# A decoder block on 8 cores: weights no longer held back at two stage changes, two sums in one instruction, x read back set by set

### Which function is being tuned?

```python
h = rmsnorm(x, norm_w[l])
proj = jnp.einsum('bsd,de->bse', h, w_in[l])
u_p, z_p, u_c, b_c, c_c, z_c, g_logit = jnp.split(proj, SPLIT_POINTS, axis=-1)
y_pool = causal_multiscale_pool(u_p, pool_w[l], pool_scale[l]) * jax.nn.silu(z_p)
y_conv = causal_gated_shortconv(u_c, b_c, c_c, conv_w[l], conv_b[l]) * jax.nn.silu(z_c)
ys = jnp.stack([y_pool, y_conv], axis=2)
br = jnp.einsum('bsnc,ncd->bsnd', ys, w_branch[l])
gates = jax.nn.sigmoid(g_logit.reshape(b, s, N_BRANCHES, d) + gate_b[l])
merged = jnp.sum(gates * br, axis=2)
x = x + jnp.einsum('bsd,de->bse', merged, w_out[l])
return rmsnorm(x, final_norm_w)          # after the one layer
```

### What does the change do?

The three waits that hold weights back are taken out. The sums M5 = a11 + a12 and M2 = a21 + a22 of a normalized pair become one instruction of twice the size, so that its semaphore counts 4 for a pair and not 5. The read of x + product back waits, for each third of the twelve blocks, for the last product on the set of tiles that it overwrites, and not for the end of all products.

```diff
-                    t.wait_ge(h_sums, 16 * 5)
+                    t.wait_ge(h_sums, 16 * 4)
...
-                add(tile(p, M5), a11, a12).then_inc(h_sums, 1)
-                add(tile(p, M2), a21, a22).then_inc(h_sums, 1)
+
+                add(TILES[:, p, M5:M2 + 1:M2 - M5], H[:, 0:T].rearrange("q (h c) -> q h c", h=2),
+                    H[:, T:2 * T].rearrange("q (h c) -> q h c", h=2)).then_inc(h_sums, 1)
...
-            s.wait_ge(pe_prod, NT * NG)
             for n in range(12):
+                s.wait_ge(pe_prod, NT * (NG - 1) + (M1, M7, M6)[n // 4] + 1)
                 s.dma_start(out=final_half(n, 0).rearrange("q (c b) e -> q c b e", c=2), in_=halves(xn_d[n])[:, 0]).then_inc(
                     x_in[n], 16)
...
             for g in range(2, NG + 2):
-
-                if g == NA + 2:
-                    p.wait_ge(lo_in[NT - 1], 16)
-                elif g == NA + 4:
-                    p.wait_ge(hi_in[NT - 1], 16)
-                elif g == NB + 1:
-                    p.wait_ge(gate_in[GATE_PLACE[31]], gate_loaded(31))
                 for which in RAW_ORDER:
                     weights_in(g, which)
```

More of the change, by code:

```diff
@@ L228, in tile @@
         def tile(p, t):
+            if t is None:
+                return TILES[:, p]
             return BIGb[:, (p * NT + t) * TH:(p * NT + t + 1) * TH]
         def stg(t):
+            if t is None:
+                return STG[:, :].rearrange("q (t c) -> q t c", t=NT)
             return STG[:, t * TH:(t + 1) * TH]
@@ L563, in scalar_program @@
             a.wait_ge(h_copied, 16 * 2)
-            a.wait_ge(h_sums, 16 * 5)
+            a.wait_ge(h_sums, 16 * 4)
             a.wait_ge(pe_first, 16)
@@ L1054, in vector_program @@
                     v.wait_ge(h_copied, 2 * (p - 1))
-                    v.wait_ge(h_sums, 5 * (p - 1))
+                    v.wait_ge(h_sums, 4 * (p - 1))
                     v.wait_ge(pe_first, p - 1)
```

### What did one profiled run look like?

One profiled execution on the slowest core, in us unless ns is written; L12 is line 12 of the kernel. 1 busy time (PEld: TensorE's weight loads), 2 busy tenths in 40 slices (PEclk: granted clock), 3 DMA queues, 4 the chain that ended last, 5 costly groups with the idle time before them and its releaser, 6 DMA issues.

```text
span 2997.4 us, 39569 instructions; the slowest of 8 cores (2987.9 to 2997.4 us)
## 1 busy us (share of the span) xinstructions
PE 2823.8 (94%) x14314; PEld 1288.3 (43%) x14314; DVE 1766.7 (59%) x2451; ACT 483.0 (16%) x723; POOL 285.4 (10%) x544
## 2 busy tenths in 40 slices
PE   6799999999999999999999999999879999599993
PEld 2344444444444444444444444444334444244441
DVE  5864455645565545745543443436689998466557
ACT  5421111011111111011111111112111111111110
POOL 0000000000000000000000000011111111000000
PEclk9999999999999999999999999999989999899996
DMA  9655655565565555464566666669989999777789
GB/s 261 126 103 97 111 97 92 97 121 86 95 103 89 109 96 98 78 123 85 97 125 128 133 133 131 131 118 222 192 210 208 209 220 197 177 180 173 177 210 320
DMA packets 175707, 431.55 MB, mean 144 GB/s; under 512 B 12448, under 2 KB 85024, under 8 KB 163488
## 3 DMA queue, kind: packets, MB, share of 16 engines
q0 software_dynamic: 77760, 237.01, 49.1%
q1 hardware_dynamic: 97760, 192.02, 19.3%
HBM read 578.54 MB, written 87.43 MB: 222 GB/s over the span
## 4 chain that ended last, share of the span: by engine, by line
PE 86%; DVE 5%; DMA 4%; SPq 3%; issue 2%; ACT 0%; DVEq 0%; another core or an unknown queue 0%; POOL 0%; ACTq 0%; POOLq 0%
PE ps L364 83%; DMA BIG<-x 2%; SPq L1305 2%; DVE PL L1059 1%; DVE BIG L678 1%; PE ps L451 1%; PE ps L383 1%; DMA PW<-gate_hold 1%; DVE BIG L1157 1%; PE ps L459 1%; PE ps L359 0%; DVE BIG L681 0%; DMA WR<-wo 0%; DVE STG L678 0%; DMA WR<-wbr 0%
## 5 line engine op out<-in xcount | busy, mean ns | idle before, releaser
L364 PE MATMUL ps<-BIG,WR 128*128 128x512 bf16 x11872 | 2615.5, 380 | 65.4 <-DVE WR L681 48.0
L364 PEld LDWEIGHTS ps<-BIG,WR 128*128 128x128 bf16 x11872 | 1158.1, 98 | 1477.1 <-issue 86.4
L678 DVE TENSOR_TENSOR WR<-WR 128x2048 bf16<-128x2048 bf16 (+1 forms) x384 | 388.6, 1034 | 47.9 <-PE ps L359 44.4
L678 DVE TENSOR_TENSOR BIG<-ps,SV 128x512 f32<-128x512 f32 x288 | 191.8, 686 | 325.7 <-PE ps L364 310.0
L1371 POOL DMA_DIRECT2D WR<-win x316 | 166.7, 530 | 1769.5 <-PE ps L364 1680.0
L681 DVE TENSOR_TENSOR WR<-WR 128x2048 bf16<-128x2048 bf16 (+1 forms) x259 | 267.7, 1034 | 20.4 <-DMA WR<-wo 13.4
L359 PE MATMUL ps<-hh,WR 128*128 128x16 bf16 x1536 | 261.8, 170 | 2.4 <-ACT PL L569 2.4
L636 ACT ACTIVATE SV<-ps 128x512 f32<-128x512 f32 x128 | 76.5, 598 | 1109.5 <-PE ps L364 1011.9
L778 DVE TENSOR_TENSOR SV<-SV,ps 128x512 f32<-128x512 f32 x128 | 87.6, 685 | 253.7 <-ACT SV L660 253.5
L660 ACT ACTIVATE SV<-ps 128x512 f32<-128x512 f32 x128 | 76.4, 597 | 686.4 <-PE ps L364 686.4
L786 DVE TENSOR_TENSOR SV<-SV,ps 128x512 f32<-128x512 f32 x128 | 87.5, 684 | 161.5 <-PE ps L364 161.5
(11 more groups left out here) (100 smaller groups left out, 901.8 us busy)
## 6 DMA issues: line engine op xcount, KB each, us to landing
WR<-win POOLq DMA_DIRECT2D x292, 512.0 KB, 6.5
WR<-wbr POOLq DMA_DIRECT2D x128, 256.0 KB, 9.6
BIG<-x SPq DMA_DIRECT2D x26, 1024.0 KB, 26.0
WR<-wo POOLq DMA_DIRECT2D x52, 512.0 KB, 9.7
gate_hold<-BIG SPq DMA_DIRECT2D x22, 1024.0 KB, 4.0
BIG<-gate_hold SPq DMA_DIRECT2D x15, 1024.0 KB, 14.4
ys_hold<-STG SPq DMA_DIRECT2D x16, 896.0 KB, 18.1
BIG<-ys_hold SPq DMA_DIRECT2D x14, 1024.0 KB, 19.2
```

Of the source, the lines that this page charges most:

```text
L364: ins = t.matmul(bank(g, name)[:, 0:TH], w[:, k * 128:(k + 1) * 128], operand(g, m, k), start=fresh and k == 0, stop=k == K - 1, skip_grou ...
L678: return v.tensor_tensor(out=out, in0=in0, in1=in1, op=ALU.add)
```

### How long did it take before?

| what | value |
|---|---|
| median of 3 runs | 3003.19 us (2997.36 to 3344.25) |
| profiled execution, its time | 2998.93 us |
| profiled execution, span of the slowest core | 2997.4 us |
| TensorE busy (matmul) | 2823.8 us, 94% |
| VectorE busy | 1766.7 us, 59% |
| ScalarE busy | 483.0 us, 16% |
| chain that ended last, share of TensorE | 86% |
| chain, shares of VectorE, DMA, SyncE's queue | 5%, 4%, 3% |

### Faster or slower?

Run time stayed within half a per cent, down by 0.35%.

The kernel after takes 2987.5 us as the median of 6 runs (2982.77 to 2991.11), against 3000.28 us before. The ratio is 0.9965, with a 95% interval of 0.9955 to 0.9975, so about 10.5 us are gained. Runs in which some cores ran at a visibly lower clock are left out of all ratios and of the times of the experiments, but not of the median of 3000.28 us, which is why the two medians lie 12.8 us apart. The profiled execution took 2991.11 us, with a span of 2989.6 us.

A forecast was written before the change was run, and what follows sets the result against it. TensorE was taken to bound the kernel nearly everywhere, standing still for data at the two stage changes. The terms 13 + 3 - 4 + 3 + 1 = 16 us less gave 2987 us from 3003, with a range of 2964 to 3014 us.

The forecast's parts named there:

- 12 us were expected at the first change: First of two stage changes where TensorE waits for data: 13 us from the gate load, 3 of clock, 4 lost on tiles.
- 3 us at the second: Second stage change, chain through tile loads and a load of x: 3 us gained from changed order of bytes.
- the tiles come later and take some 4 us back: First stage change: weights sent early compete with the tile loads, which costs some 4 us.
- 13 us for a shorter gate load: First stage change: without the burst of held weights the 25.60 us gate load halves, giving 13 us.
- 3 us of clock: First stage change: 3 us expected from TensorE's granted clock, 0.85 from 2130 to 2190 us before.
- the bytes ahead of it in the queues stay the same, only their order changes: I count 3 us: Second stage change: bytes queued ahead of the 20.64 us load of x stay equal; their new order gives 3 us.
- the strongest way to the other side: Both stage changes: early weights slow the tiles, TensorE waits 10 to 15 us longer at each, gate load stays slow; 3028 us.
- The small parts: Reading x back earlier, at the end, gives nothing; the merged sum, replacing two of 0.38 us sixteen times, gives 1 us.

### Why was the prediction right in its sum and wrong in its parts?

**The main cause.** The gain comes from one of the three holds, that of the output weights until the last gate has landed. With it alone taken out, the kernel ran at 0.9952 (0.9933 to 0.9972) of the time before, as fast as with the whole change (0.9965). It cost time because of the order of the transfers. Held back, 12 weight loads left in one go at 2502.93 us on the slowest core:

```profile
2502.93 6.45 POOL L1371 DMA_DIRECT2D WR<-wo  x12 [31.31 <-DMA BIG<-gate_hold]
```

That is 6 us after SyncE had begun with its seven loads of upper tiles, whose issue took 62.9 us. The load of x that the third group of the output stage adds to stands behind those seven in the same queue; it was issued at 2563.22, landed 20.64 us later, and TensorE stood still for 18.9 us (17 to 19 on all cores). Without the hold the weights leave group by group from 2473 to 2503 us, and eight of the twelve are issued before the seven loads begin (2493). The first issue and one of the last in the kernel after:

```profile
2473.12 1.06 POOL L1376 DMA_DIRECT2D WR<-wo  x2 [6.38 <-PE ps L368]
...
2497.30 1.05 POOL L1376 DMA_DIRECT2D WR<-wo  x2 [6.38 <-PE ps L368]
```

Over the cores the seven then took 30.1 to 62.0 us to issue, where they had taken 59.8 to 63.3, and VectorE's wait for x fell from 33 to 35 us to between 1 and 24. The waits for upper tiles (6 to 9 us) all but went too, and waits of 4 to 22 us for the last gate came in their place. The core of the last two rows is the one on which the seven still took 62.0 us and nothing was won; its weights left group by group too, and why it fared worse is not shown.

That the hold acts through this load is shown by a kernel that kept all holds and only moved the load of x ahead of the last four of the seven: TensorE's wait for x was gone on all cores, and it ran at 0.9955 (0.9937 to 0.9973). With the same load moved and the holds out as well, the kernel ran at 0.9938 (0.9916 to 0.9961), which the intervals don't tell apart.

**The sum was right by luck:** 16 us less and 2987 us were forecast, and 10.5 us and 2987.5 were measured (with three more runs the median of before is 3 us lower than the one forecast from). Two errors cancel: 12 us were expected at the first change, where nothing was won, and 3 us at the second, where the mean core won 11.6.

**The first change: the step "the tiles come later and take some 4 us back" was wrong.** 13 us for a shorter gate load and 3 us of clock were counted against these 4. With the two holds of this change alone taken out, the time did not change (0.9995, 0.9982 to 1.0007). The stretch of the gate load, from the first to the sixth store of merged tiles, became 11.3 us shorter, close to the 13, but that of the tile loads ahead of it 10.4 us longer, and not 4. The trace of before shows the transfer engines busy for 0.98 of the time from 2090 to 2130 us, so there was hardly any idle time to take these weights. The clock gave nothing: 0.83 was granted from 2130 to 2190 us after, 0.85 before. TensorE still stops around there: 9.5 us behind the gate load and, in five waits, 14.3 us for tiles. The median of a tile load (from ys_hold, KB each, us from issue to landing) rose once weight loads went beside it, before and then after:

```profile
BIG<-ys_hold SPq DMA_DIRECT2D x14, 1024.0 KB, 19.2
```

```profile
BIG<-ys_hold SPq DMA_DIRECT2D x14, 1024.0 KB, 24.8
```

With only these two holds taken out it is 23.7 to 25.7 us on the eight cores, against 17.7 to 19.4 before. The Trainium skill, in "DMA: Bandwidth & Descriptors", section "Queues, rings and completion order", says that each transfer engine takes turns between the queues that have work, a packet at a time. The slower tile loads fit this, but no run here shows the turns themselves.

**The second change: the step "the bytes ahead of it in the queues stay the same, only their order changes: I count 3 us" was wrong.** From the thirteenth store of merged tiles to the fourth store of x + product, the order was worth 11.6 us on the mean core (216.5 to 204.9), and some 14 us of time with this hold alone taken out (0.9952). Before, all twelve weight loads ran beside the seven tile loads that the awaited load of x stands behind; after, eight of the twelve are issued before these seven, in part into idle time of the transfer engines. The prediction took equal bytes for nearly equal time, and did not ask which of GpSimd's transfers run beside the loads that are awaited.

**What the strongest way to the other side got right.** It had the early weights take the engines from the tiles at both changes, for 3028 us. This happened at the first change (10.4 us), and in another form at the second, where the last gate now comes late: VectorE waited up to 22.1 us for it on a core of the kernel after. But on all cores but the slowest this was less than the waits for x and for tiles that went.

**Why the time gained less than the mean core.** The mean core gained 15.5 us in the traces and the time 10.5. The second change took 215.5 to 217.8 us on all cores before and takes 196.8 to 217.6 after: how long the gate and x are awaited now differs from core to core, and the time is that of the slowest of eight. In the two traces the slowest core won 7.8 us, and none of it at the second change: 5.3 us lie ahead of the first change (its first tile load goes out at 2038.27 and not 2043.58), where only the merged sum was changed, so they are mostly a difference between cores and executions. The gain in time rests on the runs, not on this pair of cores.

**The small parts were right.** Reading x back set by set gives nothing, since SyncE comes to these loads at 2885.70 us, after the last product at 2882.9. The merged sum gives about 1 us, as forecast, though the prediction read its 0.38 us a sum from the row of two differences beside the sums (0.76 us); the two sums took 0.75. From the first product of the second batch on normalized pairs to the first product of the groups it took 74.59 us before (105.45 to 180.04) and takes 73.65 after (104.61 to 178.26) on the slowest cores. The other cores agree: 74.59 to 74.63 before, 73.61 to 73.65 after.

### What carries over to other kernels?

Before a wait that holds transfers back is removed or added, list all queues that are busy in that stretch, and ask which single load is awaited last and what stands ahead of it; moving that one load can be worth as much as lifting the hold (0.9955 and 0.9952 here). In a stretch whose transfer engines are at 0.98, count the delay of the loads already there in full against the gain: here it was 10.4 us against 11.3. Read a stage on all cores: a gain that one of the eight doesn't get is not in the time of that execution.

### What did the runs show that was not expected?

The transfer engines were idle under the hold, and it cost little or nothing. From 2485 to 2495 us their share was low in the kernel before (the last two columns are the share and GB/s), and full in the kernel after:

```profile
2485.00:2490.00 5.00, 5.00 (x25) 2.25 (x23) 4.79 (x9) 0.66 (x2) 0.00 (x0) 1.00 0.41 137
2490.00:2495.00 5.00, 5.00 (x25) 2.26 (x24) 4.79 (x11) 0.60 (x1) 0.00 (x0) 1.00 0.07 16
```

```profile
2485.00:2490.00 5.00, 5.00 (x25) 2.29 (x24) 4.79 (x11) 0.60 (x1) 1.58 (x3) 1.00 1.04 245
2490.00:2495.00 5.00, 5.00 (x25) 2.25 (x24) 4.06 (x7) 1.19 (x2) 0.53 (x1) 1.00 0.98 129
```

That is 7.6 us (2.95 + 4.65) of unused transfer time in a stretch that is otherwise full, and yet the kernel that kept the hold and moved the load of x can't be told in time from the one that filled the gap and moved it (0.9955 and 0.9938, with intervals that overlap; 2.7 us apart in the stretch of the second change).

Issuing a load can take long: the seven loads of 0.9 MB at the second change kept SyncE's queue for 30 to 63 us on the cores before and after, where a single load of x at 2885.29 us took 0.33, so that whatever stands behind them is late by that, even when all it waits for is done.
